# Re-ordered merge, stores moved to SyncE in the experts, and a deeper combine in a mixture-of-experts block

### What is the reference?

```python
merged = jax.nn.sigmoid(ga) * y_att + jax.nn.sigmoid(gp) * y_pool
mix_out = merged @ w_out[l]
x = x + gate_m * rms_norm(mix_out, g_post_mix[l])
u = rms_norm(x, g_pre_ffn[l]) * (1.0 + scale_f) + shift_f
f = routed_experts(u, w_router[l], b_router[l], w_gate_up[l], b_gate_up[l],
                   w_down[l], b_down[l])
x = x + gate_f * rms_norm(f, g_post_ffn[l])

# routed_experts, per token: logits = u @ w_router + b_router; top 4 of 32; softmax of the 4
gu = lax.ragged_dot(xs, w_gate_up, group_sizes) + b_gate_up[eid_s]
gate, up = gu[:, :D_FF], gu[:, D_FF:]
gate = jnp.minimum(gate, 7.0)
up = jnp.clip(up, -7.0, 7.0)
act = (up + 1.0) * (gate * jax.nn.sigmoid(1.702 * gate))
y = lax.ragged_dot(act, w_down, group_sizes) + b_down[eid_s]
out = zeros.at[tok_s].add(y * w_s[:, None])
```

### Which lines change?

In `merge` the loaded tiles have four buffers, the router matmuls stand between the two halves of the next product, a tile is split one step earlier, and the first tiles are loaded and split ahead of the weights. In `dispatch` one wait stands two operations later. In `experts` the output stores and the first weight loads of the next slot are issued by SyncE in one order; TensorE turns the last hidden tile at the start of its down tile; one-tile slots have their own order on VectorE and ScalarE; empty slots do no semaphore work. In `combine` there are four gather buffers and eight for sums, ScalarE does the first weighting, and the residual, now stored in the output by `merge`, is added by the storing DMA.

```diff
 merge
-        x = sb("e_x", [P, 2, D])
+        x = sb("e_x", [P, LOADS, D])          (LOADS = 4, mraw likewise)
-            load(0, 0)
-            load(1, 1)
+            for t in range(LOADS):
+                load(t)
-            stages = ((take_rank, 5), (logits, 3), (low, 0), (norms, 1), (place, 5), (choose, 3))
+                for fn, lag in ((take_rank, 5), (logits, 3), (norms, 1), (low, -1), (place, 5), (choose, 3)):
-            pipeline(pe, [(rank, 4), (route, 2), (product, 0), (turn, 1)], NT)
+            for n in range(NT + 5):
+                if 0 <= n - 4 < NT:
+                    rank(n - 4, n % 2)
+                if n < NT:
+                    product(n, n % 2, 0)
+                if 0 <= n - 2 < NT:
+                    route(n - 2, n % 2)
+                if n < NT:
+                    product(n, n % 2, 1)
+                if 0 <= n - 1 < NT:
+                    turn(n - 1, (n - 1) % 2)
 experts, SyncE
+                for i in range(RAW):
+                    ahead(i)
+                down_from_last(sp, n, CH, store, skip)
+                ahead(RAW)
+                ahead(RAW + 1)
+                down_from_last(sp, n, CH + 1, store, skip)
 experts, ScalarE
-                for c in (CH, CH + 1):
-                    down_from_last(act, n, c, down, skip)
+                down_from_last(act, n, CH, down, skip)
+                with act.If(n > 1):
+                    hidden_high(CH - 1, 0)
+                    rows(s + 1, after, 0)
+                    rows(s + 1, after, 1)
+                    ahead(0)
...
 experts, VectorE
-            def idle():
-                for b in range(RING):
-                    dve.sem_inc(stored[b], 16 * len(visits[b]))
+                def down_alone():
+
+                    skip(CH, (3, 2, 1))
+                    rows(s + 1, after, 0)
+                    next_low(0)
+                    hidden_low(CH - 1, 0)
+                    rows(s + 1, after, 1)
+                    outputs(CH, 0)
+                    skip(CH + 1, (3, 2, 1))
+                    rows(s + 1, after, 2)
+                    outputs(CH + 1, 0)
+                    nc.vector.memset(mark[:, 2 * JT:], 0.0).then_inc(yread, 1)
+                    rows(s + 1, after, 3)
+                    for i in range(1, RAW):
+                        next_low(i)
 experts, TensorE
-                    if c == CH and j:
+                    if c == CH:
                         turn_hidden(c - 1, j)
...
-                                turn_hidden(c - 1, 0)
 combine
-        yg = sb("c_y", [P, 2, TOPK, D])
+        yg = sb("c_y", [P, R, TOPK, D])       (R = 4)
-        f = sb("c_f", [P, 2, D])
+        f = sb("c_f", [P, FR, D])             (FR = 8)
+                if n >= 3:
+                    t = n - 3
+                    pool.wait_ge(done, t + 1)
+                    nc.gpsimd.dma_start(od[t * P:(t + 1) * P, :], f[:, t % FR], accum_op=ALU.add).then_inc(added[t % FR], 16)
-                dve.wait_ge(xin[r], (t - r) * 8 + 16)
...
-                nc.vector.tensor_tensor(res[:, r], x1[:, r], f[:, r], ALU.add).then_inc(done, 1)
 build
-        g.x1_d = dram("x1_d", [T, D])
+        g.x1_d = out[0]
```

### What did one profiled run look like?

The page is one execution under the profiler, slowest core; times in us unless marked ns, Lnnn a source line. Parts: engine busy times, 40 slices in busy tenths (PEclk is TensorE's granted clock), DMA queues, the critical chain, the costliest instruction groups (busy, mean ns, idle before and its releaser), DMA issues. The chain is left out here.

```text
span 6384.4 us, 86169 instructions
## 1 busy us (share of the span) xinstructions
PE 5418.9 (85%) x25823; PEld 4356.5 (68%) x25824; DVE 3411.5 (53%) x5696; ACT 2237.1 (35%) x3745; POOL 643.8 (10%) x648
## 2 busy tenths in 40 slices
PE   7699999757787869786799998999998989999970
PEld 2588988546666657675678876777777767878760
DVE  1554000256676764344465658665557686566557
ACT  1411111156676740122242335333324453333331
POOL 0000000011221100023010002000001110000004
PEclk8799999879999989887899999999999999999985
DMA  5212122244643623342463449565447695445358
GB/s 188 71 68 76 66 75 74 80 155 140 204 133 119 203 100 118 120 118 80 146 225 131 156 160 331 198 220 171 156 138 248 206 329 195 154 163 198 131 169 312
DMA packets 692349, 1009.75 MB, mean 158 GB/s; under 512 B 36416, under 2 KB 516781, under 8 KB 682195
## 3 DMA queue, kind: packets, MB, share of 16 engines
q1 hardware_dynamic: 610644, 733.64, 34.0%
q0 software_dynamic: 58208, 231.53, 11.2%
q10 hardware_dynamic: 23328, 42.48, 1.7%
HBM read 771.53 MB, written 235.98 MB: 158 GB/s over the span
## 5 line engine op out<-in xcount | busy, mean ns | idle before, releaser
L1905 DVE TENSOR_TENSOR x_wl<-x_raw,x_wh 128x2048 fp32r<-128x2048 f32 x444 | 1012.2, 2288 | 405.1 <-ACT x_wh L1824 405.1
L2054 PE MATMUL x_psb<-x_wh,x_xh 128*128 128x512 f32 x2592 | 1050.4, 405 | 50.6 <-DVE x_y L1965 30.1
L2057 PE MATMUL x_psb<-x_wh,x_xl 128*128 128x512 f32 x2592 | 1024.8, 395 | 0.0
L1824 ACT CAST x_wh<-x_raw 128x2048 fp32r<-128x2048 f32 x444 | 840.9, 1910 | 507.3 <-PE x_psb L2057 379.8
L2056 PE MATMUL x_psb<-x_wl,x_xh 128*128 128x512 f32 x2268 | 898.2, 396 | 0.0
L2054 PEld LDWEIGHTS x_psb<-x_wh,x_xh 128*128 128x128 f32 x2592 | 495.9, 191 | 168.4 <-DVE x_y L1965 40.2
L2057 PEld LDWEIGHTS x_psb<-x_wh,x_xl 128*128 128x128 f32 x2592 | 495.2, 191 | 108.7
L2054 PE MATMUL x_psb<-x_wh,x_ah 128*128 128x512 f32 x1296 | 533.5, 412 | 37.4 <-DVE x_al L1931 33.9
L2057 PE MATMUL x_psb<-x_wh,x_al 128*128 128x512 f32 x1296 | 517.7, 399 | 0.0
L2056 PEld LDWEIGHTS x_psb<-x_wl,x_xh 128*128 128x128 f32 x2268 | 436.4, 192 | 85.6
L955 DVE TENSOR_REDUCE t_mx<-t_pss 128x1 f32<-128x512 f32 (+3 forms) x640 | 380.8, 608 | 186.8 <-PE t_pss L1011 94.8
(11 more groups left out here) (327 smaller groups left out, 8900.3 us busy)
## 6 DMA issues: line engine op xcount, KB each, us to landing
x_raw<-in_w_gate_up SPq DMA_DIRECT2D x592, 512.0 KB, 5.3
x_raw<-in_w_down SPq DMA_DIRECT2D x296, 512.0 KB, 4.8
y_d<-t_blank SPq DMA_DIRECT2D x8, 12288.0 KB, 57.4
y_d<-x_y ACTq DMA_DIRECT2D x162, 256.0 KB, 4.9
x_brow<-in_b_gate_up POOLq DMA_DIRECT2D x37, 1024.0 KB, 5.8
zt_d<-j_z SPq DMA_DIRECT2D x144, 256.0 KB, 2.1
wm<-in_w_mod SPq DMA_DIRECT2D x12, 2048.0 KB, 7.9
j_raw<-in_w_in POOLq DMA_DIRECT2D x22, 1024.0 KB
```

Of the source, the lines that this page charges most:

```text
L1824: nc.scalar.copy(wh[i % RAW][:, :, :], raw[:, i % RAW]).then_inc(whi, 1)
L1905: nc.vector.tensor_tensor(wl[i % RAW][:, :, :], raw[:, i % RAW], wh[i % RAW][:, :, :].bitcast(F32), ALU.subtract).then_inc(wlo, 1)
L2054: nc.tensor.matmul(out, still, wk, start=(k == 0), stop=False)
L2057: ins = nc.tensor.matmul(out, low[:, k, t], wk, start=False, stop=False)
```

### How long did it take before?

| what | value |
|---|---|
| profiled execution | 6386.3 us, span 6384.4 us |
| mean granted TensorE clock | 0.923 |
| TensorE busy | 5418.9 us (85%) |
| VectorE busy | 3411.5 us (53%) |
| ScalarE busy | 2237.1 us (35%) |
| GpSimd busy | 643.8 us (10%) |
| products of the merge | 2700 to 2978.5 us |
| experts | about 3056 to 6200 us |
| combine, first gather to the end | 6221 to 6384.4 us |

### What happened to the run time?

Faster: a run takes 1.7% less time than it did.

The changed kernel takes 6272.55 us (median of four runs, 6264.33 to 6276.9); beside it the kernel before took 6381.74 us. The ratio is 0.9829, with a 95% interval of 0.9812 to 0.9846, or about 109 us less. The forecast was 65 us less and a range that ended at 6283 us.

What follows compares the result with a forecast made beforehand. It bounded the merge's products by busy time at full clock (222 us) and the combine by DMA share (141 us), plus small waits. Gains of 46 + 11 + 3 + 5 = 65 us gave 6319 us, between 6283 and 6360.

Steps and rivals of the forecast that it cites:

- the start of the merge: Before the merge's first product: first loads compete with the weights, the earlier first product pays this back; no gain counted.
- the combine: Combine stage: gathers run ahead with deeper buffers, traffic unchanged; from 163.4 us to 152 us, 11 us less.
- the experts' loop: Experts: new order gains little, as weight streams pace one-tile experts; 3 us of gain, with 25 either way.
- the start of the experts: From token load to first expert product: the prediction had no term for it in its sum.
- The product stage: Merge products: both named waits go and the clock is full; 278.5 us falls to 232 us, about 46 us less.
- The first loads compete with the weights, which the earlier first product should pay back: Start of the merge: a cost to the loads, offset by an earlier first product; no us in the sum.
- The early turn of the last hidden tile: Experts with more than one tile: the turn now waits for the evacuation just before it, about 1.3 us.
- its weight stream should set the pace: One-tile experts: at a DMA share of 0.99 the weight stream sets the pace, whatever is stored from SyncE.
- The empty slots: Between experts and combine: skipping idle slots gives 5 us ahead of the first gather.
- The way to a slower kernel: Adding store at half speed lengthens combine 35 us, early turn costs 35 us, merge gains only 40: 6414 us; slower 0.05.

### Why was the prediction wrong: the direction was right, the gain two fifths too low?

The kernel before took 6381.7 us, the changed one 6272.6 us. The forecast was 6319 us, with a range of 6283 to 6360 us: the direction was right, the range was missed by 10 us. The forecast added up 46 us in the merge's products, 11 in the combine, 3 in the experts and 5 behind them. Four terms failed, each by 8 to 12 us: the start of the merge (nothing, measured 12 us), the combine (11, measured 23), the experts' loop (3, measured 15) and the start of the experts (nothing, measured 8).

**The main cause is the merge.** The kernel before with the new merge alone took 6315.7 us against 6382.9, so 67 of some 110 us are made there. Two things do it. First, four load buffers: the changed kernel with two of them took 6347.4 us, 75 us more, and its products 300.4 us in place of 231. Second, the order: four buffers in the old order brought the products from 279 to 248.5 us (in two other kernels the old stage took 273 us), and the new order (the router matmuls between the two halves of a product, and the split one step earlier) brought them to 231 us, where TensorE never waits once the weights are there. These two edits were not tried apart. The order helps only with the buffers: with two of them it is the slower one.

**The product stage was sized well.** Both waits that the prediction named went: TensorE waited 26.9 us for the router's transposed rows before and 0.4 us after, and ScalarE waited 131.8 us for the loads in the stage before and no longer does. The prediction took busy time times granted clock, 252 x 0.88 = 222 us, added 10 us for small waits and said 232 us; measured 230.8 us. Of the 48 us gained there, 23 are idle time (26.5 to 3.3 us) and 24 are time at the lower clock (busy 252.0 to 227.5 us for the same matmuls). Deeper buffers that remove waits bring the idle time and the clock that the idle time cost.

**"The first loads compete with the weights, which the earlier first product should pay back" failed as a term.** It was counted as nothing. The first product came 12 us sooner after the start of the stage (24.4 to 12.3 us). The trace before shows why: there it stood behind all eight weight pieces and the split of the first tile. The weights themselves come no sooner, so a part of the lead is waited away: the first 24 matmuls are through 26.1 us after the start of the stage, before it was 31.9 us.

**The combine was sized at half.** The prediction reckoned with gathers that run ahead, and the whole gain hangs on them: the changed kernel with two gather buffers has a combine of 162.4 us, as long as before (163.3), and with four 140.5 us. But it held the traffic fixed (the profile counts 50.9 MB before and 42.5 MB after, as the residual is no longer loaded), took the busy share times the time as a floor (163.4 x 0.86 = 141 us), and then put 11 us of waits on top, 152 us. Measured were 140.5 us at a share of 0.93, so 131 us of filled time: the floor was none, and that the measured time comes near 141 us is chance. With two gather buffers the share is 0.88 of 162.4 us, 143 us filled for the same 80 transfers and 42.5 MB. The filled time is thus not fixed by what is moved, and share times time gives no floor. The share is rough besides: from 6150 to 6250 us of the changed kernel it reads 1.03.

**The experts were counted at 3 us and gave 15.** The early turn of the last hidden tile costs near what was forecast, 20.1 us in 21 slots, 1.0 us each for 1.3. What failed is the other side. It was held for nothing, as a one-tile slot runs at a DMA share of 0.99, so that its weight stream should set the pace whatever is stored from where. But the gain lies just there.

Measured from the last output of a slot to that of the next, the nine one-tile slots that follow another one take 432 us together before and 420 after (429 to 432 in the four kernels with the old experts, 420 to 424 in the four with the new). The 14 slots at a change between one tile and more take 1130 and 1122 us (1127 to 1132 and 1119 to 1124). The 14 larger slots that follow a larger one (the first slot from its first product) take 1557 and 1561 us (1555 to 1557 and 1558 to 1562), so they lose a little. A share near 1 was no ceiling either. The same one-tile slot before and after (us, busy time and count of TensorE, its weight loads, VectorE, ScalarE and GpSimd, then clock, DMA share and GB/s) moves its bytes at 330 and at 340 GB/s:

```profile
5127.30:5173.40 46.10, 37.70 (x161) 29.50 (x161) 38.19 (x44) 26.53 (x22) 9.09 (x7) 0.96 1.01 330
```

```profile
5034.60:5079.40 44.80, 38.01 (x160) 29.53 (x160) 38.24 (x44) 26.19 (x23) 7.81 (x7) 0.96 1.03 340
```

Over the whole loop, TensorE's waits on the evacuation fell by 21 us and those on the hidden subtraction ahead of the products by 14 us (33.9 to 20.1), while those on the hidden tile rose by 15 us (48.1 to 63.3). Its waits in the loop therefore hardly moved in sum (208 to 205 us), and its busy time fell from 2911 to 2900 us at a granted clock of 0.98 for 0.97: 11 of the 15 us are time at the lower clock. Which of the changes in the loop does it (the stores from SyncE, the order for one-tile slots, or the earlier load) was not taken apart.

**The empty slots were right:** 5 us forecast, 5.5 us measured from the last product of the experts to the first gather (24.0 to 18.5 us), the same in every kernel with the new experts. It was not tried apart from the other edits of the experts.

**The start of the experts was not in the sum.** It gives 8 us (35.2 to 27.3 us from the token load to the first product). It does not belong to one part of the change: the new experts alone have 28.0 us, but so has the old experts' code behind the new merge (27.1 us) and behind the old merge with four buffers (25.9 us). Only the two kernels with both parts old have 35.2 and 35.8 us. In the kernel before the second weight piece is cast 10.6 us after the first (3054.2 and 3064.8 us), after the change 5.5 us. All eight traces fit one account: where SyncE issues the first weight load 2 us or more ahead of GpSimd's first gather of token rows (2.2 and 2.3 us with the old experts, 8.7 to 9.3 us with the new ones) the start takes 25.9 to 28.7 us, and where both are issued within 0.4 us of each other it takes 35.2 and 35.8 us. That the gathers delay the second weight piece was not tested by a run of its own.

**The way to a slower kernel did not come.** The adding store of the combine was feared at half speed. With the combine alone changed the kernel took 6359.6 us against 6382.9, 23 us less, and the stage 140.4 us.

### What carries over to other kernels?

Where TensorE is busy, runs at a mean granted clock below 1 and waits a little in every tile, its time without the waits is sized by busy time times clock; that held within 2 us of 223 us in four versions of the merge's products (222, 221, 224 and 225 us). Size a stage that is limited by transfers by what stops the next request, not by bytes or busy share: the gathers' depth gave 22 us, with fewer bytes and less vector work giving nothing without it. An earlier place in an in-order queue is only good when what it waits for is surely there: the new order with two buffers was 21 us slower than the old one with two.

### What did the runs show of the hardware?

GpSimd issues the gathers of the combine, and it waits for different things before and after. GpSimd's waits in the combine before (6221.5 to 6384 us), and then after (6128 to 6268 us):

```profile
POOL c_y L2158 <- DVE c_f L2206: 54.2, 13, 6.8
```

```profile
POOL out_dram L2243 <- DVE c_f L2298: 23.9, 11, 6.6
...
POOL c_y L2237 <- issue: 19.2, 63, 0.3
```

Before, the gathers waited 54.2 us for the sum of two tiles back; after, no gather waits for a sum, and what holds GpSimd is the adding store, which stands in the same queue. More overlap does not make one transfer faster: in the changed kernel a gather of 512 KB lands after a median of 8.3 us with four buffers and 6.2 us with two. (In the old combine, with two buffers and the residual's loads beside the gathers, it is 7.7 us.) The Trainium skill gives on its page "DMA: Bandwidth & Descriptors", in the section "Anatomy of one DMA — SWDGE (gpsimd) path", about 2.0 us plus the bytes at 436 GB/s for one transfer, which would be an estimate of 3.2 us for 512 KB; the traces are well above it in both cases, with several gathers in flight at once.

The output stores of the experts land sooner in the kernels where SyncE issues them, in one order with the weight loads. Rows of the DMA issues, before (ScalarE) and after (SyncE):

```profile
y_d<-x_y ACTq DMA_DIRECT2D x162, 256.0 KB, 4.9
```

```profile
y_d<-x_y SPq DMA_DIRECT2D x162, 256.0 KB, 2.3
```

The kernels with the new experts show 2.1 to 2.3 us and those with the old ones 4.8 to 4.9 us. The queue by itself is not the cause: the last four stores of the kernel before, after the last weight load, landed after a median of 2.0 us from ScalarE's queue too. This points to the weight loads beside the other stores, but no run here tests it.
